# Eight places in each ring of expert rows, two weight items on chip

### What does this kernel compute?

```python
q = (x @ w_q).reshape(T, 8, 256)                     # 8 heads
s1 = einsum('thd,hnd->thn', q[..., :128], subkeys[:, 0])
s2 = einsum('thd,hnd->thn', q[..., 128:], subkeys[:, 1])
v1, i1 = top_k(s1, 16);  v2, i2 = top_k(s2, 16)
best, ci = top_k(all sums v1 + v2, 16)               # of 256 per head
expert = i1[ci // 16] * 128 + i2[ci % 16]            # 8 x 16 = 128 experts per token
act = gelu(einsum('thkd,td->thk', u_tab[expert], x))
out = einsum('thk,thkd->td', softmax(best) * act, v_tab[expert])
```

### What was edited?

Both rings of expert rows have eight places in place of six. On-chip memory for that comes from three other places: the weight slots are two in place of three; the samples' values and masked keys move from partitions 32 to 39 of buffers of their own or of `X` to partitions 96 to 103 of `X` and of a part of `R` that the heads leave unused there; and the cosine and sine tables leave the constants and are loaded for one half of the tokens at a time. With two slots, the SyncE queue asks for the gate items and the first output items one place later, and for output item 2 after the normalization's parameters.

```diff
--- before.py
+++ after.py
@@ -22,7 +22,7 @@
 WIDTH = [HP, HT]
 
 
-RU, RV = 6, 6
+RU, RV = 8, 8
 NDIAG = 6
 LAG = 24
 AHEAD = 3
@@ -41,13 +41,12 @@
 ROTATED = [[0], [1], [2, 3], []]
 
 
-SLOTW, WSLOT = 3, 2560
+SLOTW, WSLOT = 2, 2560
 I_V, I_GATE, I_WOUT, I_Q, I_PG, ITEMS = 7, 11, 16, 20, 32, 36
 
 CONSTS = {}
 _at = 0
-for _n, _w in (("ident", 128), ("perm", 128), ("onesg", 96), ("onesh", 128), ("dmat", 512), ("cos", 520),
-               ("sin", 520), ("chunkmask", HT), ("mask16", 8), ("causal", 256), ("rqdec", 256),
+for _n, _w in (("ident", 128), ("perm", 128), ("onesg", 96), ("onesh", 128), ("dmat", 512), ("chunkmask", HT), ("mask16", 8), ("causal", 256), ("rqdec", 256),
                ("rkdec", 256), ("headsel", 62), ("g128", 2), ("gam", 2), ("eye8", 64), ("eps", 1),
                ("iota", 16)):
     CONSTS[_n] = (_at, _w)
...
@@ -333,6 +332,7 @@
         C = sb("C", 128, NCONST)
         WR = sb("WR", 128, SLOTW, WSLOT)
         SM = sb("SM", 128, NSMALL)
+        ROPE = sb("ROPE", 128, 2, HT)
         LB = sb("LB", 128, 16)
         ST = sb("ST", 128, 5, 16)
         GU = sb("GU", 128, RU, D)
@@ -340,7 +340,7 @@
         DIAG = sb("DIAG", 128, NDIAG, 128)
         YS = sb("YS", 128, D)
 
-        R = sb("R", 128, 16272)
+        R = sb("R", 128, 15248)
 
         def view(at, *dims):
             n = 1
@@ -356,25 +356,26 @@
 
         Z = view(0, 16, HT)
         OT = view(4224, 10, HT)
-        V = view(6864, 3, D)
-        P = view(9936, 2, 4, NC, CH)
-        S = view(11984, NC, 96)
-        T1 = view(9936, 4, HT)
-        T2 = view(10992, 4, HT)
-        ROT = view(12100, HT)
-        KM = view(13520, 2, CT, 128)
-        SCT = view(15568, 2, 2, 128)
-        SR = view(16080, 2, 96)
-
-        VS = slice(32, 32 + NS)
-        KMS = X[VS, 4, :].rearrange("p (c d) -> p c d", c=NS)
+        V = view(6864, 2, D)
+        P = view(8912, 2, 4, NC, CH)
+        S = view(10960, NC, 96)
+        T1 = view(8912, 4, HT)
+        T2 = view(9968, 4, HT)
+        ROT = view(11076, HT)
+        KM = view(12496, 2, CT, 128)
+        SCT = view(14544, 2, 2, 128)
+        SR = view(15056, 2, 96)
+
+        VS = slice(96, 96 + NS)
+        VSAMPLE = X[VS, 4, :]
+        KMS = R[VS, 4224:4224 + NS * 128].rearrange("p (c d) -> p c d", c=NS)
         SCROWS = slice(64, 64 + 2 * CH)
         SCCOPY = X[SCROWS, 4, 0:HP]
 
         QT = view(0, 8, HT)
-        SC = [view(4224, 2 * PH * NKEY), view(13520, 2 * PH * NKEY)]
+        SC = [view(4224, 2 * PH * NKEY), view(12496, 2 * PH * NKEY)]
         LNP = view(6864, 2, D)
-        PT = view(9936, 2, HT)
+        PT = view(8912, 2, HT)
 
         SS = sb("SS", 128, NS, 96)
         RS = sb("RS", 128, HT)
...
@@ -684,7 +685,7 @@
                                 for h in range(2):
                                     last = nc.tensor.matmul(b[h * 64:h * 64 + 64, c, 0:DV[f]],
                                                             KMS[:, 4 * half + c, h * 64:h * 64 + 64],
-                                                            V[VS, 2, vcols(f, h)], start=True, stop=True)
+                                                            VSAMPLE[:, vcols(f, h)], start=True, stop=True)
                             done(last, "dls", s, f, half)
                     for step in STEPS[i][3:4]:
                         yield "sp", s, step
@@ -906,6 +907,9 @@
 
             def mixer(s):
                 L, hf = divmod(s, 2)
+                if s:
+                    sp.wait_ge(sems["z_ready"], s)
+                sp.dma_start(ROPE[:, :, :], rope[hf]).then_inc(sems["rope_loaded"], 16)
                 if hf == 0:
                     if s:
                         sp.wait_ge(sems["on_scaled"], 10 * s)
@@ -919,7 +923,7 @@
                         wait_full(sp, "os", s - 2, SEQ[5], 1)
                         sp.wait_ge(sems["ss_stored"], 16 * 6 * L)
                     sp.dma_start(SS[:, :, :], st_in[L, SEQ[0]]).then_inc(sems["ss_loaded"], 16)
-                for j in range(3):
+                for j in range(2):
                     item(L, I_GATE + j, "gate", s, j)
 
                 def new_states(i):
@@ -934,15 +938,16 @@
                     sp.dma_start(st_p[L, f], FIN[:, i % 2, :]).then_inc(s_stored[i % 2], 16)
 
                 for i in range(6):
-                    if 2 <= i <= 3:
-                        item(L, I_GATE + i + 1, "gate", s, i + 1)
-                    if 4 <= i:
-                        item(L, I_WOUT + i - 4, "wout", s, i - 4)
+                    if 2 <= i <= 4:
+                        item(L, I_GATE + i, "gate", s, i)
+                    if i == 5:
+                        item(L, I_WOUT, "wout", s, 0)
                     if hf:
                         new_states(i)
-                item(L, I_WOUT + 2, "wout", s, 2)
+                item(L, I_WOUT + 1, "wout", s, 1)
                 wait_full(sp, "o", s, SEQ[-1], 1)
                 norm(L, 0)
+                item(L, I_WOUT + 2, "wout", s, 2)
                 item(L, I_WOUT + 3, "wout", s, 3)
                 for c in range(4):
                     item(L, I_Q + 3 * c, "q", s, 2 * c)
@@ -1118,7 +1123,8 @@
                 def value(i, l):
                     rows = value_rows(tiles[l])
                     b = wait_full(act, "v", s, i, l)
-                    emptied(nc.scalar.activation(V[rows, l, i * 256:(i + 1) * 256], b[rows, 0:256], ACT.Copy),
+                    v = V[:, l, :] if l < 2 else VSAMPLE
+                    emptied(nc.scalar.activation(v[:, i * 256:(i + 1) * 256], b[rows, 0:256], ACT.Copy),
                             "v", s, i, l)
 
                 for i in range(4):
@@ -1410,13 +1416,13 @@
 
                 def rotate(r):
                     scale = 1.0 if r < 2 else 48 ** -0.5
-                    c = slice(hf * HP, hf * HP + w)
                     z = Z[:, 12 + r, 0:w]
                     b = wait_full(dve, "rot", s, r)
+                    dve.wait_ge(sems["rope_loaded"], 16 * (s + 1))
                     emptied(nc.vector.scalar_tensor_tensor(out=ROT[:, 0:w], in0=b[:, 0:w], scalar=scale,
-                                                           in1=const("sin")[:, c], op0=ALU.mult, op1=ALU.mult),
+                                                           in1=ROPE[:, 1, 0:w], op0=ALU.mult, op1=ALU.mult),
                             "rot", s, r)
-                    nc.vector.scalar_tensor_tensor(out=z, in0=z, scalar=scale, in1=const("cos")[:, c],
+                    nc.vector.scalar_tensor_tensor(out=z, in0=z, scalar=scale, in1=ROPE[:, 0, 0:w],
                                                    op0=ALU.mult, op1=ALU.mult)
                     dve.drain()
                     nc.vector.tensor_tensor(z, z, ROT[:, 0:w], ALU.add)
...
...
```

More of the change, by code:

```diff
@@ L316, with build @@
 sample_found sample_gate sample_known sample_idx sample_gelu sample_w""".split()
-DMASIGNALS = "consts_loaded small_loaded lnp_loaded pt_loaded ss_loaded ss_stored y_stored".split()
-def build(nc, x_in, wstream, ptab, small, lnp, lblog, st_in, consts, utab, vtab, y_out, st_p, st_s):
+DMASIGNALS = "consts_loaded rope_loaded small_loaded lnp_loaded pt_loaded ss_loaded ss_stored y_stored".split()
+def build(nc, x_in, wstream, ptab, small, lnp, lblog, st_in, consts, rope, utab, vtab, y_out, st_p, st_s):
     fp32, i32, u32 = mybir.dt.float32, mybir.dt.int32, mybir.dt.uint32
@@ L383, in build @@
         FIN = sb("FIN", 128, 2, 96)
-        SG = view(12400, 2, 256)
-        SCS = view(12912, 2, 2 * NKEY)
+        SG = view(11376, 2, 256)
+        SCS = view(11888, 2, 2 * NKEY)
         EQT = sb("EQT", 128, 2, TOPK, TOPK)
@@ L1922 @@
     gamma = np.log1p(-np.exp2(-5.0 - np.arange(4)))
+    cos, sin = np.zeros((128, T), f32), np.zeros((128, T), f32)
     for h in range(2):
@@ L1926 @@
             cols["perm"][a, b] = cols["perm"][b, a] = 1
-            cols["cos"][a] = cols["cos"][b] = np.cos(ang[i])
-            cols["sin"][a], cols["sin"][b] = -np.sin(ang[i]), np.sin(ang[i])
+            cos[a] = cos[b] = np.cos(ang[i])
+            sin[a], sin[b] = -np.sin(ang[i]), np.sin(ang[i])
     i = np.arange(128)
@@ L1938 @@
     consts = np.concatenate(list(cols.values()), axis=1)
+    rope = np.zeros((2, 128, 2, HT), f32)
+    for hf in range(2):
+        c = slice(hf * HP, hf * HP + WIDTH[hf])
+        rope[hf, :, 0, :WIDTH[hf]], rope[hf, :, 1, :WIDTH[hf]] = cos[:, c], sin[:, c]
     def arr(a):
@@ L2017 @@
     arrays = {"x": x, "wstream": ws, "ptab": pt, "small": small, "lnp": lnp, "lblog": lblog, "st_in": st_in,
-              "consts": consts, "utab": u, "vtab": v}
+              "consts": consts, "rope": rope, "utab": u, "vtab": v}
     outs = {"y": (T, D), "st_p": (DEPTH, 6, 128, 96), "st_s": (DEPTH, 6, 128, NS, 96)}
```

### Where does the old version spend its time?

The page is one execution under the profiler, slowest core; times in us unless marked ns, Lnnn a source line. Parts: engine busy times, 40 slices in busy tenths (PEclk is TensorE's granted clock), DMA queues, the critical chain, the costliest instruction groups (busy, mean ns, idle before and its releaser), DMA issues. The chain is left out here.

```text
span 3851.6 us, 40057 instructions
## 1 busy us (share of the span) xinstructions
PE 3243.2 (84%) x12680; PEld 1885.7 (49%) x12680; DVE 2752.6 (71%) x6292; ACT 959.3 (25%) x1957; POOL 2446.7 (64%) x2164
## 2 busy tenths in 40 slices
PE   8897597899878799788788799999888779786877
PEld 7576364555445366344465256555556335222433
DVE  1636878887688987767678986788768878745443
ACT  2421122333122223223212222233311223112211
POOL 0002455777776656767776654777877677778773
PEclk9778898999989999988789999998999999999999
DMA  5025898999999899988999989999999999999996
GB/s 183 34 77 192 284 334 300 361 351 353 378 378 410 316 346 377 358 310 325 361 365 405 357 293 332 357 344 326 378 367 366 395 353 379 409 370 339 383 397 247
DMA packets 331042, 1269.90 MB, mean 330 GB/s; under 512 B 38336, under 2 KB 39616, under 8 KB 313808
## 3 DMA queue, kind: packets, MB, share of 16 engines
q0 software_dynamic: 299520, 1090.65, 75.7%
q1 hardware_dynamic: 31312, 176.67, 11.9%
HBM read 1259.74 MB, written 7.44 MB: 329 GB/s over the span
## 5 line engine op out<-in xcount | busy, mean ns | idle before, releaser
L854 PE MATMUL Y<-GV,DIAG 128*128 128x512 f32 x3296 | 1694.8, 649 | 396.3 <-DMA GV<-in_vtab,IDX 344.1
L1040 POOL DMA_INDIRECT GU<-in_utab,IDX x1024 | 1178.6, 1151 | 575.5 <-issue 270.0
L1040 POOL DMA_INDIRECT GV<-in_vtab,IDX x1024 | 1167.9, 1140 | 531.6 <-issue 252.4
L1792 DVE SCALAR_TENSOR_TENSOR GU<-GU,X 128x1024 f32<-128x1024 f32 x1024 | 1237.8, 1224 | 335.1 <-DMA GU<-in_utab,IDX 333.4
L854 PEld LDWEIGHTS Y<-GV,DIAG 128*128 128x128 f32 x3296 | 632.5, 204 | 1224.5 <-issue 960.4
L549 PE MATMUL A<-XT,WR 128*128 128x264 f32 (+1 forms) x2496 | 586.1, 392 | 27.7 <-issue 15.4
L549 PEld LDWEIGHTS A<-XT,WR 128*128 128x128 f32 x2496 | 486.7, 196 | 154.9 <-issue 81.6
L1296 ACT ACTIVATE DIAG<-C,WGT 128x128 f32<-128x128 f32 x824 | 298.1, 391 | 511.2 <-PE Y L854 312.7
L1837 DVE SCALAR_TENSOR_TENSOR YS<-GV,WGT,YS 128x1024 f32<-128x1024 f32 x200 | 258.8, 1294 | 44.9 <-DMA GV<-in_vtab,IDX 26.6
L768 PE MATMUL D<-WR,R 96*128 96x256 f32 (+3 forms) x800 | 191.3, 397 | 20.8 <-POOL R L1014 20.8
L768 PEld LDWEIGHTS D<-WR,R 96*128 96x128 f32 (+3 forms) x800 | 142.6, 180 | 77.0 <-POOL R L1014 22.7
(11 more groups left out here) (214 smaller groups left out, 2950.7 us busy)
## 6 DMA issues: line engine op xcount, KB each, us to landing
WR<-in_wstream SPq DMA_DIRECT2D x96, 1024.0 KB, 8.0
WR<-in_wstream SPq DMA_DIRECT2D x36, 1280.0 KB, 9.4
GU<-in_utab,IDX POOLq DMA_INDIRECT x1024, 7.0
GV<-in_vtab,IDX POOLq DMA_INDIRECT x1024, 7.0
R<-in_lnp SPq DMA_DIRECT2D x14, 512.0 KB, 8.9
SS<-in_st_in SPq DMA_DIRECT2D x12, 384.0 KB, 6.3
out_st_s<-SS SPq DMA_DIRECT2D x12, 384.0 KB, 6.7
WR<-in_wstream SPq DMA_DIRECT2D x16, 256.0 KB, 6.9
```

Of the source, the lines that this page charges most:

```text
L854: last = nc.tensor.matmul(Y[0:rows, c], scaled, GV[:, v % RV, c], start=(j == 0), stop=(j == end - 1))
L1040: pool.indirect_dma_start(ring[:, i % places, :], None, table, bass.IndirectOffsetOnAxis(ap=idx, axis=0)).then_inc(fetched[i % places], 16)
L1792: nc.vector.scalar_tensor_tensor(out=u, in0=u, scalar=1.0, in1=X[:, tile_of(g), :], op0=ALU.mult, op1=ALU.mult, accum_out=SCORE[:, g % 2, ...
```

### How long did it take before?

| | |
|---|---|
| median of 3 executions | 3845.56 us (3844.66 to 3866.25) |
| the profiled execution, its span | 3851.6 us |
| busy share PE, DVE, ACT, POOL | 84%, 71%, 25%, 64% |
| moved by DMA | 1269.90 MB, 330 GB/s over the span |
| packet time of the gathers, of the SyncE queue | 75.7%, 11.9% of 16 engines' span |
| DMA share in stretches of 400 us, from 0 | 0.36, 0.89, 0.97, 0.94, 0.92, 0.93, 0.94, 0.97, 0.98, then 0.87 in the last 252 us |

### What was predicted before the run?

Past 400 us it took the kernel as a DMA stream of gathered expert rows, with consumers and DMA starving in turn. 3845.6 us - 75 (deeper rings) + 20 (weight waits) gave about 3790 us, range 3705 to 3850.

### What happened to the run time?

About level: a run takes 0.48% more time than it did.

The changed kernel took 3873.18 us (median of 19 executions, 3857.72 to 3897.17), the kernel before 3855.91 us in the same comparison (median of 19, 3838.03 to 3866.29). The ratio is 1.0048, with a 95% interval of 1.0034 to 1.0063: about 17 us slower, where 3790 us had been forecast. The profiled execution of the changed kernel has a span of 3877.9 us.

What follows compares the result with a forecast made beforehand.

Steps and rivals of the forecast that it cites:

- 12 x 8.1 = 97 us: Query projection: with two weight slots, three late loads in each of four mixers add 97 us of TensorE waits.
- Most falls where TensorE waits for rows anyway; I charge 20 us: Query projection: of 97 us of new weight waits, most overlap TensorE's 344.1 us of row waits; 20 us is charged.
- the gain of the rings, 75 us: Expert-row stream after 400 us: two more places per ring let GpSimd run further ahead, saving about 75 us.
- 40% of the 184 us: From 400 to 3600 us DMA is idle 184 us (mean share 0.9425); deeper rings recover 40% of that.
- The moved data: The smaller tables and the samples' values, moved to make room, shift the time by a few us at most.
- The rival: Expert-row stream: rings gain nothing, all 97 us of weight waits count, about 3943 us; chance 0.10 for over 1% slower.

### Why was the prediction wrong?

The forecast was 3790 us, with a range of 3705 to 3850 us; the changed kernel took 3873 us. As a change, about 55 us less were forecast and 17 us more were measured. It named both effects and got both signs right, but it took the gain one and a half times to almost twice too large (75 us, measured 49 and 41 us) and the cost three times too small (20 us, measured 66 us), so the sum came out on the wrong side.

**The main cause.** Giving up the third weight slot costs more than the two more places in each ring give back. With two slots and the rings left at six places the kernel took 3922.1 us, 66 us over the kernel before (ratio 1.0180, 1.0137 to 1.0223). With the rings at eight and the subkey items moved out of the weight slots, which takes the waits for weights in the query projections away, it took 3817.35 us, 38 us under it (0.9903, 0.9864 to 0.9941). The change has both effects at once, 66 us lost and 49 us won, and ends 17 us slower (1.0048, 1.0034 to 1.0063).

**Where the cost arises: foreseen rightly.** The prediction said that query, subkeys, query would leave an item whose slot comes free only when the item is needed, three times in each of four mixers, 12 x 8.1 = 97 us. The trace shows just twelve waits of the dense projections for weights, 80.2 us in all, and at the last of them the load of the query item begins when the item before it is done, 1.7 us before it is needed. With the subkeys in buffers of their own and rings of six, the time is that of the kernel before (3858.15 us, ratio 1.0002, 0.9982 to 1.0022): within some 9 us, this one order of loads is all of what two slots cost.

**The step that failed: "Most falls where TensorE waits for rows anyway; I charge 20 us".** It was argued from a sum over the whole kernel (344.1 us of waits of TensorE for rows) and not from the stretch. In the three query projections that run beside the rows, TensorE of the kernel before is busy 283.7 of 284 us, with no wait for a row, at a DMA share of 0.99 to 1.01: neither has a gap in which a stall of 7 us could hide. With two slots and rings of six places the same matmuls took 369 us, at a DMA share of 0.85 to 0.88. That is DMA idle for about 52 us there, an estimate from the shares and the lengths. Part of the 85 us is made up later, and 66 us are left at the end. Three of the twelve waits, 21.7 of 82.5 us, did fall where the prediction said: ahead of the rows, where the kernel before waits 20.89 us for its first row, and there the first sum came 4.4 us later only.

Two things go with each of the other nine waits. The sums of rows stand behind the waiting projection in TensorE's program, so they do not start; the second ring fills, and GpSimd waits for a place in it (4.0 to 12.3 us at the nine waits of the changed kernel). And the projections behind a wait run slowly: at one of them 16 matmuls took 6.10 us in place of 3.72 us, at a mean granted clock of 0.63, and over the changed kernel the projections' busy time rose from 586.1 to 618.9 us. How the 66 us divide between the bare wait and the slower matmuls behind it, no run separates.

On the order, the Trainium skill's "PSUM — Partial Sum Buffer", section "Engine vs sequencer instructions", states that matmuls start and complete in program order. The trace agrees: no sum starts in the 7.03 us of the wait. On the clock, the Trainium skill's "TensorE: Matmul & The Clock Gate", section "HAM oscillation — how this bites in real kernels", describes a matmul loop that is throttled again after each wait for a DMA. The trace agrees: the mean granted clock is 0.63 in the 7 us in which this wait ends and the projection runs, and 1.00 in the 11 us that follow.

**The mis-sized term: the gain of the rings, 75 us.** The mechanism holds: with four places in each ring the kernel before took 4062.6 us (1.0544), with six 3856 us. But the prediction took 40% of the 184 us in which DMA is idle, a guess. With the waits for weights out of the way, going from six places to eight is worth 3858.15 - 3817.35 = 41 us. In the kernel of the 3817.35 us the mean DMA share from 400 to 3600 us is 0.954, idle for 148 us: 36 us, or 20% of the 184 us, were recovered, where 40% had been put. (With the moved data alone, at the time of the kernel before, the same sum gives 168 us, so the 36 us are uncertain by some 16 us.) From four places to six it is 207 us, from six to eight 41 us: the first two places were worth five times the next two.

**What was right.** The moved data were put at a few us at most: with them alone the kernel took 3855.32 us (0.9984, 0.9958 to 1.0011).

**The rival** that was named for the slower side (no gain by the rings and all 97 us on the path, 3943 us) was too high on the cost, where 66 of the 97 us came out, and wrong on the gain, which was 49 us and not nothing. It was nearer than the forecast on the cost, but not on the gain.

### What carries over to other kernels?

Ask of a wait that a change adds whether the engine is idle in that stretch, not whether it is idle somewhere: read the engine's work in order of time where the new wait will fall. When slots of a ring are taken away, walk through the order of the items, and look for a small item between two uses of a large one; with two slots such an item made the next large load start too late, three times in each of four mixers here, and small buffers of its own (2 x 512 floats a partition, in idle memory) brought back 64 us. Fewer waits for data (133 us less on TensorE here) are no gain by themselves when another wait on the same engine takes their place.

### What was not expected?

The slow projections after each wait were not in the forecast: the dense projections' mean matmul went from 391 and 392 ns to 406 and 408 ns, 33 us in all, beside 80 us of waits. Together that is more than the 66 us that two slots cost, since the waits ahead of the first row hardly count and some of the rest is made up later. Nor was the steepness of the ring's depth: two places fewer cost 207 us, two more gained 41 us. The two more places gained 49 us with TensorE's stalls and 41 us without them; the two figures are too near for their uncertainty to tell them apart.
